# First feed-forward matmul from plain f32 weights, in two column halves of the array

### What is the reference?

```python
x = x + gate1 * rms_norm(merged @ w_out[l], g_post_mix[l])
h2 = rms_norm(x, g_pre_mlp[l]) * (1.0 + scale2) + shift2
ff = jnp.square(jax.nn.relu(h2 @ w_ff1[l])) @ w_ff2[l]
x = x + gate2 * rms_norm(ff, g_post_mlp[l])
```

### What does the change do?

`f1` takes its weights from `raw` as they land, as plain f32, and its tokens from `tmp2` (h2, plain f32, 64 columns). The 128-row blocks of the contraction with an even index write rows 0-63 of the bank, by array columns 0-63, those with an odd index rows 64-127, by columns 64-127. The fold adds the two as before. The units of `f1` have no split, and their slot in `raw` is free when TensorE has read it. The split of h2 in two parts is gone.

```diff
+NATIVE = ("f1",)
...
-        _units = [(_s[1], _s[2], _h, False) for _h in gemm_units(_s)]
+        _units = [(_s[1], _s[2], _h, _s[1] in NATIVE) for _h in gemm_units(_s)]
...
-    if step[0] in ("head", "gemm"):
+    if step[0] in ("head", "gemm") and step[1] not in NATIVE:
         return SPLIT_AT[step[1], step[2], gemm_units(step)[-1]]
...
-           or SPLIT_AT["ob", 0, 0] <= _s < SPLIT_AT["f1", 0, 0] and _s % POOL_SHARE == 1]
+           or SPLIT_AT["ob", 0, 0] <= _s < SPLIT_AT["f2", 0, 0] and _s % POOL_SHARE == 1]
...
-        return {"oa": o_own, "ob": yg_own, "out": mg_own, "f1": h2_own, "f2": ff_own}[name][:, k, :]
+        return {"oa": o_own, "ob": yg_own, "out": mg_own, "f1": tmp2, "f2": ff_own}[name][:, k, :]
...
         elif name == "f1":
-            pe.wait_ge(S["h2_lo"], 1)
+            pe.wait_ge(S["h2_v"], 1)
...
                 for part in units:
+                    own_ready(pe, name, part * ks + ks - 1)
+                    if name in NATIVE:
+                        u = UNIT_AT[name, n, part]
+                        landed(pe, u)
+                        for k in range(ks):
+                            half = out[k % 2 * OWN:(k % 2 + 1) * OWN, 0:cols]
+                            ins = pe.matmul(half, own_parts(name, part * ks + k),
+                                            raw[:, u % RAW, k * cols:(k + 1) * cols], start=part == 0,
+                                            stop=part == total - 1)
+                        if part < total - 1:
+                            ins.then_inc(S["w_used"], 1)
+                        continue
                     lo_ready(pe, SPLIT_AT[name, n, part])
-                    own_ready(pe, name, part * ks + ks - 1)
...
-            elif kind == "rrep" and step[1] == 1:
-                act.wait_ge(S["h2_v"], 1)
-                act.activation(h2_own[:, :, 0:OWN], tmp2[:, :, :], ACT.Copy).then_inc(S["h2_hi"], 1)
...
-                    if name == "f2":
-                        dve.wait_ge(S["h2_lo"], 1)
                     dve.tensor_copy(tmp2[:, feats, :], by_f).then_inc(f_free, 1)
...
-                    dve.wait_ge(S["h2_hi"], 1)
-                    dve.tensor_tensor(h2_own[:, :, OWN:2 * OWN], tmp2[:, :, :], h2_own[:, :, 0:OWN].bitcast(F32),
-                                      ALU.subtract).then_inc(S["h2_lo"], 1)
```

More of the change, by code:

```diff
@@ L377, in own_tile @@
         return spent[:, first * 2 * OWN:(first + chunks) * 2 * OWN].rearrange("p (c n) -> p c n", n=2 * OWN)
-    yg_own, mg_own, h2_own, ff_own = own_tile(0, 16), own_tile(16, KC), own_tile(24, KC), own_tile(32, 32)
+    yg_own, mg_own, ff_own = own_tile(0, 16), own_tile(16, KC), own_tile(32, 32)
     xt = sb("xt", [P, KC, WIN])
@@ L487, in program @@
                  "m_v", "y_done", "y_v", "yt_done", "yt_v", "yg", "yg_sq", "yg_inv", "yg_hi", "yg_lo",
-                 "mg", "mg_hi", "mg_lo", "o_sq", "o_inv", "x1_v", "h2_v", "h2_hi", "h2_lo", "f_q", "f_hi",
+                 "mg", "mg_hi", "mg_lo", "o_sq", "o_inv", "x1_v", "h2_v", "f_q", "f_hi",
                  "f_lo", "fin", "stored", "ada_v", "ada_part"):
```

### What does the profiler show before the change?

How to read it: one execution, slowest core, us unless ns; L and a number is a source line. 1 busy time by engine, 2 the same in 40 slices (tenths; PEclk the granted TensorE clock), 3 DMA queues, 4 the chain that set the end, 5 groups by cost and what they waited for, 6 DMA issues and landing times.

```text
span 593.7 us, 7215 instructions; the slowest of 8 cores (584.1 to 593.7 us)
## 1 busy us (share of the span) xinstructions
PE 498.4 (84%) x2552; PEld 406.1 (68%) x2552; DVE 415.7 (70%) x626; ACT 273.9 (46%) x400; POOL 208.6 (35%) x117
## 2 busy tenths in 40 slices
PE   2952968796999999999999979999987547888884
PEld 2952966775657888788888858887855446666553
DVE  2697569356227987269795897748887746777984
ACT  2212366134536545245445423434556516777772
POOL 0087154034113855048563432314644210221100
PEclk9999979676789999988898989899987667888998
DMA  8997326060761853089868564622668744999990
GB/s 222 347 325 264 100 95 205 20 242 7 260 200 35 266 195 110 0 264 339 281 181 249 176 185 172 196 88 72 210 216 287 279 142 140 312 326 327 326 335 23
DMA packets 33155, 118.97 MB, mean 200 GB/s; under 512 B 3808, under 2 KB 4064, under 8 KB 33120
## 3 DMA queue, kind: packets, MB, share of 16 engines
q1 hardware_dynamic: 33120, 118.52, 61.0%
HBM read 118.24 MB, written 0.26 MB: 200 GB/s over the span
## 4 chain that ended last, share of the span: by engine, by line
PE 52%; DVE 18%; issue 16%; ACT 4%; DMA 4%; POOL 3%; SPq 1%; POOLq 0%; DVEq 0%; ACTq 0%
PE bank L742 22%; PE bank L799 8%; DVE ada L1157 5%; DVE wlo L541 4%; DMA raw<-in_w 4%; PE bank L728 3%; PE bank L762 3%; ACT whi L536 2%; POOL sqx L1524 2%; PE bank L813 2%; PE bank L715 2%; PE bank L755 2%; DVE cv L1252 2%; PE bank L898 1%; DVE ev L1157 1%
## 5 line engine op out<-in xcount | busy, mean ns | idle before, releaser
L541 POOL TENSOR_TENSOR wlo<-raw,whi 128x1024 fp32r<-128x1024 f32 (+1 forms) x62 | 153.6, 2486 | 202.9 <-ACT whi L536 202.9
L536 ACT ACTIVATE whi<-raw 128x1024 fp32r<-128x1024 f32 (+1 forms) x166 | 167.4, 1045 | 36.7 <-DMA raw<-in_w 26.1
L541 DVE TENSOR_TENSOR wlo<-raw,whi 128x1024 fp32r<-128x1024 f32 x104 | 147.2, 1446 | 25.1 <-ACT whi L536 24.7
L742 PE MATMUL bank<-h_parts,whi 128*128 128x512 f32 (+1 forms) x512 | 150.5, 383 | 7.0 <-DVE cv L1252 7.0
L799 PE MATMUL bank<-whi,h_parts 128*128 128x512 f32 (+1 forms) x312 | 119.3, 396 | 18.7 <-DVE h_parts L1425 6.3
L799 PE MATMUL bank<-wlo,h_parts 128*128 128x512 f32 (+1 forms) x312 | 113.2, 376 | 0.0
L742 PEld LDWEIGHTS bank<-h_parts,whi 128*128 128x128 f32 x512 | 96.3, 202 | 22.9 <-issue 7.7
L742 PE MATMUL bank<-h_parts,wlo 128*128 128x512 f32 (+1 forms) x256 | 96.8, 378 | 0.0
L799 PEld LDWEIGHTS bank<-whi,h_parts 128*128 128x128 f32 x312 | 66.9, 215 | 37.0 <-DVE wlo L541 14.8
L1157 DVE SCALAR_TENSOR_TENSOR ada<-raw,silu_c,ada 128x512 f32<-128x512 f32 x68 | 86.0, 1274 | 5.7 <-DMA raw<-in_w 4.1
L1252 DVE SCALAR_TENSOR_TENSOR cv<-bank,vec,cv 128x255 f32<-128x255 f32 (+3 forms) x192 | 66.6, 414 | 13.6 <-ACT cv L994 13.6
(11 more groups left out here) (207 smaller groups left out, 571.0 us busy)
## 6 DMA issues: line engine op xcount, KB each, us to landing
raw<-in_w SPq DMA_DIRECT2D x217, 512.0 KB, 6.5
xt<-in_xt SPq DMA_DIRECT2D x4, 512.0 KB, 9.7
raw<-in_w SPq DMA_DIRECT2D x4, 352.0 KB, 12.0
con<-in_con SPq DMA_DIRECT2D x1, 604.5 KB, 6.1
out<-tmp SPq DMA_DIRECT2D x1, 256.0 KB, 2.1
row<-in_row SPq DMA_DIRECT2D x1, 160.0 KB, 3.7
vec<-in_vec SPq DMA_DIRECT2D x1, 141.0 KB, 2.1
pos<-in_pos SPq DMA_DIRECT2D x1, 2.5 KB, 1.9
```

Source lines behind the costliest of these rows:

```text
L536: act.activation(whi[:, s % RING, 0:n], raw[:, SPLITS[s] % RAW, 0:n], ACT.Copy).then_inc(S["w_hi"], 1)
L541: eng.tensor_tensor(wlo[:, s % RING, 0:n], raw[:, SPLITS[s] % RAW, 0:n], whi[:, s % RING, 0:n].bitcast(F32), ALU.subtract).then_inc(done, 1)
L742: ins = pe.matmul(out, wx[:, s % RING, cols], hx[:, k, toks], start=k == 0 and m == 0, stop=k == KC - 1 and m == 2)
```

### How fast was the old version?

| what | before |
|---|---|
| time, median of 2 runs | 598.75 us (598.59 to 598.91) |
| profiled execution: time | 595.53 us |
| profiled execution: span of the slowest core (core 4) | 593.7 us |
| spans of the 8 cores | 584.1 to 593.7 us |
| busy share of PE, DVE, ACT, POOL | 84%, 70%, 46%, 35% |
| weight units | 217 of 512 KB and 4 of 352 KB, median 6.5 and 12.0 us from issue to landing |
| share of DMA queue 1 over the span | 61.0% |
| f1 and f2 together | 64 units of 512 KB |

### Faster or slower?

The kernel now needs 0.81% more time.

The changed kernel takes 602.83 us (median of 29 runs); the kernel before takes 598.28 us (26 runs, timed beside it). The ratio is 1.0081, 95% interval 1.0055 to 1.0107: slower by 4.8 us (3.3 to 6.4), which is within 2%.

What follows compares the result with a forecast made beforehand. The prediction took weight transfer to bound both feed-forward matmuls, with lost prefetch moving the end. It summed 6.5 - 1.3 - 2.5 to about 3 us slower, 602 us, range 597 to 612 us.

Steps and rivals of the forecast that it cites:

- The time of both matmuls is set by the weight transfer, not by TensorE or the splits: Both feed-forward matmuls: queue saturated from 510 us at 316 GB/s, about 1.65 us a unit; ScalarE and VectorE don't end the stage.
- The main cause: fewer weight units are held while the norms run: Prefetch before the first FF matmul: 9 units wait instead of about 13, 6.5 us of transfer lost.
- TensorE breaks even if the column halves overlap: First FF matmul: two f32 matmuls a unit take about 0.93 us, as four fp32r did, below the transfer's 1.65.
- The number of units: Prefetch for the first FF matmul: about 13 units landed by 490 us before, 9 waiting after, four fewer.
- What a missing unit costs, and the early restart: Before the first FF matmul: four units cost 6.5 us; first slot free 2 to 3 us sooner, counted as 2.5.
- The 1.3 us of the h2 copy and subtraction: Ahead of the first FF matmul: h2's copy and subtraction, 0.64 and 0.70 us, fall away, counted as 1.3 us gained.
- The strongest way to the other side: First FF matmul: halves do not overlap, 1.85 us a unit, TensorE-bound, end about 13 us later, 612 us; chance 0.16.

### Why was the prediction right, and where a step of it missed?

The prediction was 602 us with a range of 597 to 612; measured were 602.83 us, 0.8% slower than before. The cause it named is the cause, though several of its terms were off and partly cancelled: that the sum came out so near is in part luck. Below, "the stretch" is the time from the moment when VectorE has written h2 to the issue of the output store.

**"The time of both matmuls is set by the weight transfer, not by TensorE or the splits."** Right for the end, not for f1 of the kernel before. There ScalarE takes 6.65 us for each block of four units, with 1.68 us of it waiting for GpSimd, and never waits for a landing until 71 to 75 us after h2; its pace, 1.66 us a unit, is the 316 GB/s that the prediction read as the queue's limit. A DMA share of 1.00 stood beside 316 and beside 332 GB/s. In the changed kernel TensorE waits for landings from 22 to 30 us after h2 on. Since f2 eats up the lead and waits for its last units at the queue in both kernels, splitting 32 units less (VectorE falls from 8.0 to 0.9 us busy in ten) did not shorten the whole.

**The main cause: fewer weight units are held while the norms run.** A split unit leaves its raw slot and waits in the split rings, so the kernel before holds 9 raw and 5 split units when h2 is ready; the changed one holds the 9 in the raw ring, and its queue stands still for 23.5 us on core 1 (460.1 to 483.6) instead of 15.7 us. That lengthens the stretch from 100.2 to 104.2 us. Given five idle buffers as extra slots, so that 14 units wait again, the changed kernel takes 99.8 us in it; with one unit split ahead instead of five, the kernel before takes 103.1 us in it, without any plain f32 matmul in f1. So this is shown both ways for the stretch, which holds 4.0 us (3.1 us on the higher clocked die, 2.7 us on the two cores whose clock in the stretch was near that of the kernel before) of the 4.8 us (3.3 to 6.4) between the kernels' times. That whole kernel times move by the same amount in those two runs was not shown: the chips' own spread of 25 to 36 us hid it.

**TensorE breaks even if the column halves overlap.** Right: 0.91 us a unit where 0.93 was estimated. Records of f32 matmuls start 0.43 us apart on one half alone, and in pairs 0.43 us apart when the two halves alternate, which is a factor of 2.0. The Trainium skill (TensorEngine Tiling (Array Packing), Theoretical Speedup) gives up to 2x for a dimension of 64 or less; this trace agrees.

**The number of units.** Mis-sized: the prediction took 13 waiting units and a loss of four; the traces have 14 and a loss of five.

**What a missing unit costs, and the early restart.** This is the step that failed. The prediction charged 1.65 us for each missing unit and gave back 2 to 3 us because the first slot comes free on TensorE's read. That slot comes free 2.1 us after h2, and 2.9 us in the kernel before, so only 0.8 us sooner, with the copy and subtraction that fell away already in it: the mean clock of those ten microseconds is about 0.75, and the first unit takes 1.7 us (its pairs of records start 0.85 us apart, where they start 0.43 us apart at full clock). Most of what is given back comes later. Busy time by stretch from h2 on, core 1 of the kernel before:

```profile
core 1: us, PE busy (x) PEld busy (x) DVE busy (x) ACT busy (x) POOL busy (x), PEclk, DMA share, GB/s
483.81:493.81 10.00, 8.47 (x34) 7.06 (x35) 6.77 (x7) 7.34 (x9) 0.00 (x0) 0.76 0.41 134
493.81:503.81 10.00, 8.19 (x39) 6.26 (x37) 7.02 (x8) 6.80 (x11) 2.98 (x2) 1.00 0.92 313
503.81:553.81 50.00, 42.88 (x181) 32.82 (x182) 41.03 (x40) 38.81 (x53) 10.53 (x6) 0.90 0.99 318
```

The same stretches of the changed kernel, core 1:

```profile
core 1: us, PE busy (x) PEld busy (x) DVE busy (x) ACT busy (x) POOL busy (x), PEclk, DMA share, GB/s
481.45:491.45 10.00, 9.90 (x38) 3.87 (x40) 0.00 (x1) 0.98 (x2) 0.59 (x1) 0.75 0.59 178
491.45:501.45 10.00, 10.00 (x54) 4.34 (x52) 1.11 (x3) 3.21 (x7) 1.25 (x3) 1.00 1.00 397
501.45:551.45 50.00, 39.95 (x165) 21.21 (x160) 20.83 (x22) 22.48 (x31) 3.83 (x5) 0.90 1.01 332
```

On this core the changed kernel moves (178 + 397) x 10 us = 5.8 MB in the first 20 us and the one before 4.5 MB. The 397 GB/s are not typical: two of the eight cores have it, those that were ready 9 us before the others, whose queues still moved 58 to 170 GB/s; the rest have 303 to 330. Over all cores the medians are 5.0 MB in the first 20 us and 16.6 MB in the next 50 for the changed kernel, 4.2 and 16.0 MB for the one before. So 1.3 MB, or 2.5 of the five missing units, are made good; the other 2.5 are 4.0 us at 1.6 us each, which is what the stretch grew by. The kernel before with only one unit split ahead fits the same sum: it moves 4.8 and 16.5 MB, so that 1.9 of its four missing units remain, 3.0 us, and its stretch grew by 2.9. As it still splits all of f1, it is not the plain matmul that makes units good. What does was not tried alone. The traces fit this reading: the kernel before leaves the queue room, as it takes units in f1 at the 1.66 us of ScalarE, while fewer waiting units leave more slots open behind h2. By the runs a waiting unit is worth 0.5 to 0.9 us, roughly half of its transfer.

**The 1.3 us of the h2 copy and subtraction.** They are gone from the chain, as predicted, but they do not reach the store: with five extra slots, so that 14 units wait in both, the changed kernel's stretch is 99.8 us and the kernel before's 100.2, only 0.4 us less. The queue's last weight unit is asked for 78.3 us after h2 in both, though it restarts 0.8 us sooner. What takes the rest was not tried. One candidate is the seam to f2. ScalarE takes its work in order, and in the changed kernel its first splits of f2 wait for a unit to land while TensorE waits for the split. Timelines of ScalarE and TensorE, changed kernel, core 6:

```profile
538.61 1.06 ACT L537 ACTIVATE whi<-raw 128x1024 fp32r<-128x1024 f32 x1 [5.74 <-DMA raw<-in_w]
...
541.08 0.47 PE L811 MATMUL bank<-whi,h_parts 128*128 128x512 f32 x1 [3.23 <-DVE wlo L542]
```

**The strongest way to the other side.** The prediction feared 1.85 us a unit, f1 bound by TensorE, and 612 us without overlap. With the halves used one after the other, a unit costs 1.36 us of matmuls and 1.60 us with its share of the fold: TensorE is then busy without a gap in f1, as feared, but at the same pace as the queue, and the stretch grew by 2.5 us over the changed kernel's. That kernel still overlaps four of the eight records of each half. Without any overlap, 0.86 us a matmul would make 1.7 us a unit, and an estimated 2.0 us with its share of the fold; this case was not run. The 1.85 took 0.46 us for a record that takes 0.43. So the risk was real, and its price stays open.

**How near the sum came.** The prediction had 6.5 us for four units, 2.5 us given back and 1.3 us for h2, about 3 us in all. The runs have five units at 1.6 us, 8.0 us, of which some 4 us are made good, and of the 1.3 us only 0.4 us is seen. Measured were 4.8 us (3.3 to 6.4). The loss of units was larger, what was given back was larger too and came another way, and the h2 term was hardly there.

### What carries over to other kernels?

When the transfer sets the end of a stage, removing work from other engines does not move that end (99.8 us against 100.2 with as many units waiting), and what counts is how long the queue stands still before it: count the units that can wait there, in every buffer that holds them, not in the ring alone. Do not read a DMA share of 1.00 as proof that the queue is the limit: look whether the engine that takes the data ever waits for a landing. A stage of conversion is also a store; whoever takes it out has to give its places back, for which buffers that are idle by then will do. Price a lost unit of prefetch by what the queue does after the stall (here 0.5 to 0.9 us), since part of its 1.6 us of transfer is made good where the kernel had left the queue room.

### What did the runs show of the hardware?

- Plain f32 matmuls with 64 stationary and 512 moving columns took 0.86 us each on one half of the array (two records, 0.43 us apart). When they alternated between the halves, the records of both started within 0.01 us of each other at the same spacing, so 0.43 us a matmul (8 in 3.65 us). A plain f32 matmul with 128 stationary and 256 moving columns leaves two records 0.22 us apart, an estimated 0.86 us at 512: one half alone is no cheaper than the full width, and the gain is all in the overlap.
- With four matmuls on one half and then four on the other, the last two of the first half still ran beside the first two of the second: 8 matmuls in 5.42 us instead of an estimated 6.9 us (16 records of 0.43 us). A change of halves every few matmuls already gives part of the overlap.
- The Trainium skill (TensorE: Matmul & The Clock Gate, Why this matters for your kernels) has 2.38x for three column tiles of 32 with 512 moving columns. The two halves of 64 in f32 gave 2.0x here.
- A DMA share of 1.00 stood beside 316 GB/s, 332 GB/s and 397 GB/s. The 397 GB/s came on the two cores whose queues ran while those of the other six moved 58 to 170 GB/s; that the cores share a limit is a guess from this, and not shown.
- Two chips gave the kernel before 25 us and 36 us of spread between its runs, with the point at which h2 is ready anywhere from 475 to 520 us on single cores of the six profiles, while the stretch from h2 to the store kept to a few microseconds within each kernel.
